# Two pairs of chunks per dense feed-forward stage with seven block products in place of eight

**Profile.** One profiled execution on the slowest core, in us unless ns is written; L12 is line 12 of the kernel. 1 busy time (PEld: TensorE's weight loads), 2 busy tenths in 40 slices (PEclk: granted clock), 3 DMA queues, 4 the chain that ended last, 5 costly groups with the idle time before them and its releaser, 6 DMA issues.

```text
span 2504.9 us, 32420 instructions
## 1 busy us (share of the span) xinstructions
PE 2464.2 (98%) x11829; PEld 2026.2 (81%) x11829; DVE 1765.5 (70%) x1752; ACT 1401.5 (56%) x1524; POOL 250.4 (10%) x319
## 2 busy tenths in 40 slices
PE   9999999999999999999999999999999999999998
PEld 7788877888888888888788788778888888888887
DVE  5855558889989999999755566875465566778544
ACT  5543455777777777777544455444444445554533
POOL 3100022000000000000240121000014110300000
PEclk9999999999999999999999999999999999999999
DMA  8455454999999999999675444355548634335551
GB/s 276 168 209 194 151 148 153 378 373 372 364 373 365 369 371 364 374 367 352 217 245 198 155 176 153 136 209 204 197 163 253 222 140 183 145 144 202 202 184 68
DMA packets 89641, 595.83 MB, mean 238 GB/s; under 512 B 11648, under 2 KB 11792, under 8 KB 22080
## 3 DMA queue, kind: packets, MB, share of 16 engines
q1 hardware_dynamic: 77760, 558.99, 59.6%
q0 software_dynamic: 11776, 35.43, 5.3%
HBM read 588.09 MB, written 6.29 MB: 237 GB/s over the span
## 4 chain that ended last, share of the span: by engine, by line
PE 85%; DVE 8%; ACT 3%; issue 2%; DMA 1%; POOL 1%; DVEq 0%; SPq 0%; POOLq 0%; ACTq 0%; PEldq 0%
PE pp L676 12%; PE pp L678 12%; PE pp L677 12%; PE pp L899 6%; PE pp L895 6%; PE pp L903 6%; PE acc L678 4%; PE acc L676 4%; PE acc L677 4%; PE acc L981 3%; PE acc L987 3%; PE acc L975 3%; DVE lo_a L2911 2%; PE tp L941 2%; PE tp L688 1%
## 5 line engine op out<-in xcount | busy, mean ns | idle before, releaser
L2372 DVE TENSOR_TENSOR lo_a<-raw_a,hi_a 128x2048 fp32r<-128x2048 f32 x282 | 647.0, 2295 | 124.4 <-ACT hi_a L1732 123.6
L676 PE MATMUL pp<-hi_a,uT_hi 128*128 128x512 f32 (+1 forms) x1444 | 575.6, 399 | 4.1 <-DVE rows L2385 1.3
L678 PE MATMUL pp<-hi_a,uT_lo 128*128 128x512 f32 (+1 forms) x1444 | 560.8, 388 | 0.0
L677 PE MATMUL pp<-lo_a,uT_hi 128*128 128x512 f32 (+1 forms) x1444 | 559.3, 387 | 0.0
L1732 ACT ACTIVATE hi_a<-raw_a 128x2048 fp32r<-128x2048 f32 x282 | 538.3, 1910 | 16.0 <-DMA raw_a<-in_moe_gu 13.4
L676 PEld LDWEIGHTS pp<-hi_a,uT_hi 128*128 128x128 f32 x1444 | 271.6, 188 | 60.3 <-DVE lo_a L2279 4.4
L678 PEld LDWEIGHTS pp<-hi_a,uT_lo 128*128 128x128 f32 x1444 | 271.2, 188 | 57.8
L677 PEld LDWEIGHTS pp<-lo_a,uT_hi 128*128 128x128 f32 x1444 | 272.1, 188 | 50.9
L1753 ACT ACTIVATE hi_b<-raw_b 128x2048 fp32r<-128x2048 f32 x115 | 220.3, 1915 | 34.9 <-PE acc L987 33.7
L2411 DVE TENSOR_TENSOR lo_c<-raw_b,hi_b 128x2048 fp32r<-128x2048 f32 x87 | 199.2, 2289 | 7.4 <-ACT hi_b L1753 6.6
L1671 ACT ACTIVATE hi_a<-raw_a 128x2048 fp32r<-128x2048 f32 (+1 forms) x104 | 190.9, 1875 | 22.8 <-PE pp L678 13.9
(11 more groups left out here) (324 smaller groups left out, 3570.3 us busy)
## 6 DMA issues: line engine op xcount, KB each, us to landing
raw_a<-in_moe_gu SPq DMA_DIRECT2D x176, 1024.0 KB, 7.2
raw_b<-in_moe_wd SPq DMA_DIRECT2D x88, 1024.0 KB, 7.4
raw_a<-in_ffn_w_gu SPq DMA_DIRECT2D x88, 1024.0 KB, 6.7
raw_a<-in_w_in SPq DMA_DIRECT2D x70, 1024.0 KB, 6.8
raw_b<-in_ffn_w_down SPq DMA_DIRECT2D x44, 1024.0 KB, 5.0
raw_a<-in_ffn_gu SPq DMA_DIRECT2D x22, 1024.0 KB, 6.6
raw_a<-in_w_out SPq DMA_DIRECT2D x16, 1024.0 KB, 5.9
raw_a<-in_w_branch SPq DMA_DIRECT2D x12, 1024.0 KB, 6.2
```

The costliest lines, as they stand in the source:

```text
L676: nc.tensor.matmul(out_ap, l_hi, r_hi, start=start, stop=False, skip_group_check=True)
L677: nc.tensor.matmul(out_ap, l_hi, r_lo, start=False, stop=False, skip_group_check=True)
L678: return nc.tensor.matmul(out_ap, l_lo, r_hi, start=False, stop=stop, skip_group_check=True)
L2372: ins = nc.vector.tensor_tensor(lo_a[:, slot, cs], raw_a[:, slot, cs], hi_a[:, slot, cs].bitcast(F32), ALU.subtract)
```

**Old kernel.**

| What | Before |
|---|---|
| time, median of 3 runs (lowest to highest) | 2507.77 us (2506.74 to 2508.34) |
| profiled execution: its own time / its span | 2506.69 us / 2504.9 us |
| busy PE / DVE / ACT / POOL, share of the span | 98% / 70% / 56% / 10% |
| PE's share of the chain that ended last | 85% (DVE 8%, ACT 3%, issue 2%) |
| DMA, mean over the span | 238 GB/s |
| mean granted TensorE clock | 0.998 of full speed |

**Reference program.**

```python
def swiglu(x, wg, wu, wd):                 # first block, layer 0
    return (jax.nn.silu(x @ wg) * (x @ wu)) @ wd

def swiglu_2(x, w_gu, w_down):             # second block, twice in each of two layers
    gate, up = jnp.split(x @ w_gu, 2, axis=-1)
    return (jax.nn.silu(gate) * up) @ w_down
...
y = swiglu_2(rmsnorm(h, ffn1_pre_g[l]), ffn1_w_gu[l], ffn1_w_down[l])
```

**Change tried.** In each of the five dense stages, chunks 3 and 4 and chunks 7 and 8 are done as a pair. Two token tiles, two halves of the depth of 1024 and two chunks make eight block products of 12 matmuls each; the pair uses seven products, of sums and differences of the blocks (Winograd's form of Strassen's scheme). DVE forms the four token sums once per stage (`sides`, split by `sides_high` and `sides_low`) and four weight sums per pair (`sum_in`). Seven weight blocks of 128x2048 are split per pair. ACT copies four partial products out of PSUM (`keep`), DVE adds them in (`joined`). The down product of chunk j-1 stands between the fifth and the sixth product, that of chunk j behind the seventh. The raw and split slots are reused block by block. The hardware loop of the dense stage is written out. The diff, cut to its core:

```diff
+PAIRED = (3, 7)
+SIDES_AT = max(0, PAIRED[0] - 4)
...
 def ffn_walk(eng, experts, a_side, b_side, head, tail, paired):
-                for r in range(2):
-                    both(a_side, b_side, Chunk(0, r), e, r + 1, e, r)
-                with eng.Fori(0, (N_FCH - 5) // 2) as i:
...
+                for j in range(N_FCH - 1):
+                    if j + 1 in PAIRED:
+                        paired(Chunk(0, j + 1), e, j + 1)
+                    elif j not in PAIRED:
+                        both(a_side, b_side, Chunk(0, j), e, j + 1, e, j)
...
 # TensorE
+                def product(bank, high, low, slot, deep, start=False):
...
+                    for kk in range(4):
+                        k = 4 * deep + kk
+                        mm = split3(bank, high(kk), low(kk), wh[:, :, k, :], wl[:, :, k, :], start and kk == 0, kk == 3)
+                    mm.then_inc(s_product, 1)
...
+                def paired(c, e, j):
...
+                    first, second, third = pp[:, 1, :], pp[:, 0, :], tp[:, (g0 + j + 1) % 2, :]
+                    pe.wait_ge(s_ppv, 2 * j + ppv0)
+                    pe.wait_ge(s_blocklo, done + 1)
+                    product(first, *of_tile(0, 0), own, 0, True)
+                    pe.wait_ge(s_blocklo, done + 2)
+                    pe.wait_ge(s_sidelo, n["ffn"] + 1)
+                    product(second, *of_sides(0), own, 1, True)
+                    pe.wait_ge(s_blocklo, done + 3)
+                    pe.wait_ge(s_kept, kept + 1)
+                    product(first, *of_sides(1), other, 0)
...
+                    product(second, *of_sides(3), own, 0)
...
+                    product(first, *of_sides(2), other, 1)
+                    down(Chunk(0, j - 1), e, j - 1).then_inc(s_bused, 1)
+                    pe.wait_ge(s_blocklo, done + 6)
+                    product(third, *of_tile(0, 1), own, 1, True)
+                    turn(c)
+                    pe.wait_ge(s_blocklo, done + 7)
+                    pe.wait_ge(s_kept, kept + 4)
+                    product(first, *of_tile(1, 1), other, 0)
...
+                    down(c, e, j).then_inc(s_bused, 1)
+                    turn(c.next(), True)
...
 # ScalarE
+                def paired(c, e, j):
...
+                    keep(kept_1, 1, 1)
+                    hi_hidden(before)
+                    block_high(own, 0, block_of(raw_a, own, 1))
+                    keep(kept_5, 0, 2)
...
+                    keep(kept_6, 1, 3)
+                    block_high(own, 1, block_of(raw_a, other, 1))
+                    joined_silu(kept_6, 0, 1, True)
+                    sum_high(other, 0, block_of(raw_a, other, 0), 4)
+                    keep(kept_7, 1, 5)
...
+                    joined_silu(kept_1, 0, 3, False)
...
+                    hi_next(c, 0)
...
+                    hi_next(c, 1)
...
 # VectorE
+                def sides():
...                                                     # nine operations of 128x512 or less
+                def before_pair(c, j):
...
+                    block_low(own, 0, block_of(raw_a, other, 0), 1)
+                    sum_in(block_of(whole_a, own, 1), block_of(raw_a, other, 0), block_of(raw_a, own, 0))
+                    sum_in(block_of(raw_a, own, 0), block_of(raw_a, own, 0), block_of(raw_a, own, 1))
...
+                def paired(c, e, j):
...
+                    hidden(before, e)
+                    dve.wait_ge(s_sum_in, n["sums"] + 2)
+                    sum_in(block_of(raw_a, other, 0), block_of(raw_a, other, 0), block_of(raw_a, own, 0))
+                    block_low(own, 1, block_of(whole_a, own, 1), 2)
+                    block_low(other, 0, block_of(raw_a, other, 0), 4)
+                    turned(before)
+                    block_low(own, 0, block_of(raw_a, own, 1), 5)
+                    block_low(other, 1, block_of(raw_a, own, 0), 3, True)
+                    lo_b_rows(before)
+                    sum_in(block_of(raw_a, other, 0), block_of(raw_a, other, 0), block_of(raw_a, other, 1))
...
+                    nc.vector.tensor_tensor(kept_6, pp[:, 0, :], kept_6, ALU.add).then_inc(s_joined, 1)
+                    block_low(own, 1, block_of(raw_a, other, 1), 6)
+                    joined_hidden(kept_6, 0, rows[:, 0, FCH:2 * FCH], 2 * j + 1, True)
...
+                    nc.vector.tensor_tensor(kept_7, kept_7, kept_5, ALU.add).then_inc(s_joined, 1)
+                    joined_hidden(kept_7, 1, rows[:, 1, FCH:2 * FCH], 2 * j + 2, True)
+                    block_low(other, 0, block_of(raw_a, other, 0), 7, True)
+                    lo_b_rows(c)
...
+                    nc.vector.tensor_tensor(kept_1, tp[:, (g0 + j + 1) % 2, :], kept_1, ALU.add).then_inc(s_joined, 1)
+                    turned(c)
+                    joined_hidden(kept_1, 0, pT[:, 0, 0, :], 2 * j + 3, False)
...
+                    lo_next(c, 0)
...
+                    lo_next(c, 1)
```

More of the change, by code:

```diff
@@ L201, in program @@
             pass
+        with nc.sbuf_tensor("before_mixed", [P, TT, D], F32) as _, nc.sbuf_tensor("mixed_rows", [P, TT, D_IN], F32R) as mixed_rows:
+            pass
         t = sb("t", [P, TT, D])
@@ L205, in program @@
         hi_a = sb("hi_a", [P, 2, 4096], F32R)
+        with nc.sbuf_tensor("whole_a", [P, 2, 4096], F32) as whole_a:
+            pass
         lo_a = sb("lo_a", [P, 2, 4096], F32R)
@@ L247, in program @@
         pre_q = stat[:, 154:156]
+        pre_minus = stat[:, 156:158]
         half_pow = stat[:, 20:28]
@@ L303, in put, with mixed, block_of @@
             return (hT_hi, hT_lo)[odd][:, 3, :]
+        def mixed(part, which):
+            return mixed_rows[:, part, 512 * (which + 1):512 * (which + 2)]
+        def block_of(tile, slot, deep):
+            return tile[:, slot, :].rearrange("p (g c) -> p g c", g=2)[:, :, 1024 * deep:1024 * (deep + 1)]
+        kept_1 = pT[:, 1, :, :].rearrange("p t k -> p (t k)")
+        kept_5 = sc[:, 0, :, :].rearrange("p t k -> p (t k)")
+        kept_6 = sc[:, 1, :, :].rearrange("p t k -> p (t k)")
+        kept_7 = qkT[:, 0, :]
         acc = ctx.enter_context(nc.psum_tensor("acc", [P, 4, 512], F32))
@@ L419, in program @@
         s_mixed = sem("s_mixed")
+        s_sides = sem("s_sides")
+        s_sidehi = sem("s_sidehi")
+        s_sidelo = sem("s_sidelo")
+        s_sum_in = sem("s_sum_in")
+        s_blockhi = sem("s_blockhi")
+        s_blocklo = sem("s_blocklo")
+        s_product = sem("s_product")
+        s_kept = sem("s_kept")
+        s_joined = sem("s_joined")
         s_out = sem("s_out")
@@ L450, in wide, with ffn_walk @@
             return w[:, KD * cols:KD * (cols + n)]
-        def ffn_walk(eng, experts, a_side, b_side, head, tail):
+        def ffn_walk(eng, experts, a_side, b_side, head, tail, paired):
             head()
@@ L523, in is_last_rows, with is_before_sums @@
             return is_last(e) and isinstance(j, int) and j == N_FCH - 1
+        def is_before_sums(experts, c):
+            return experts == 1 and c.rest + 3 in PAIRED
         def both(a_side, b_side, c, ea, ja, eb, jb):
@@ L616, in expert @@
                         else:
-                            if experts > 1:
-                                side_b(c, e, N_FCH - 2 + r)
+                            side_b(c, e, N_FCH - 2 + r)
                             if ahead:
                                 ahead(r)
-                            if experts == 1:
-                                side_b(c, e, N_FCH - 2 + r)
                 if experts == 1:
-                    expert(0, 0, 0, True)
+                    for j in range(N_FCH - 2):
+                        c = Chunk(0, j)
+                        if j in PAIRED:
+                            side_b(c, 0, j)
+                            side_a(c, 0, j + 2)
+                        else:
+                            both(c, 0, j, 0, j + 2)
+                    n["a"] = a0 + N_FCH
+                    for j in range(N_FCH - 2, N_FCH):
+                        if ahead:
+                            ahead(j - N_FCH + 2)
+                        side_b(Chunk(0, j), 0, j)
                 else:
@@ L932, in gate_up, with turn @@
                         mm.then_inc(s_pp, TT // tiles)
-                def turn(c):
+                def turn(c, behind=False):
                     bank = 0 if sparse else (g0 + c.rest) % 2
@@ L940, in turn @@
                             at = (kk * tiles + tt) * P
-                            mm = nc.tensor.transpose(tp[:, bank, at:at + P],
-                                                     rows[:, tt, FCH + kk * P:FCH + (kk + 1) * P], ident[:, :])
+                            src = pT[:, 0, tt, :] if behind else rows[:, tt, FCH:2 * FCH]
+                            mm = nc.tensor.transpose(tp[:, bank, at:at + P], src[:, kk * P:(kk + 1) * P], ident[:, :])
                     mm.then_inc(s_tps, 1)
@@ new lines, in of_tile, with of_sides @@
+                def of_tile(tt, deep):
+                    ts = slice(tt * P, (tt + 1) * P)
```

(217 more changed lines are left out.)

2 lines of the change are left out of this document (added).

**Estimate beforehand.** The prediction took TensorE to bound the dense stages. Two times 2.1 us less 0.6 us per stage, over five stages, gave about 17 us less: 2491 us, range 2480 to 2506 us.

**Effect.** About level: a run takes 0.36% more time than it did.

The changed kernel takes 2515.47 us (median of 10 runs, 2512.57 to 2521.71) against 2507.36 us (10 runs, 2504.93 to 2509.75) before: ratio 1.0036, 95% interval 1.0027 to 1.0044. It is 8 us slower, where 17 us faster was forecast.

A forecast was written before the change was run, and what follows sets the result against it.

The forecast's parts named there:

- The direction: Whole kernel: forecast faster, 2491 us; chance of faster by over 0.2% 0.74, slower by over 0.2% 0.13.
- priced every large VectorE operation at 2.2 us: Pairs: a 128x2048 VectorE operation takes 2.2 us; eleven per pair where two chunks had four, about 15 us more.
- The size: Each pair: of the 2.7 us of matmuls left out, 2.1 us was entered as kept in the stage sum.
- leaving out the eighth product: Each pair on TensorE: 12 matmuls fewer, 2.7 us; ten pairs make 27 us, the most that can be gained.
- VectorE's chain from the first kept product to the low part of chunk j+2: Pair's end: nine large operations (20 us) and some 5 us of small ones, ending at 37.7 us.
- the loss by this chain: Pair's end: chain ends at 37.7 us, TensorE free at 37.2 us, so 0.5 us of the 2.7 us is lost.
- The sum: Dense stages: two times 2.1 us less 0.6 us per stage; five stages give about 17 us.
- The opening: Stage's opening: token sums, some 5 us of VectorE work, may hold the first transposes back by 0.5 us.
- The other side: Slower kernel: VectorE's chain over by 4 us a pair, late weights or waits; 13 us net lost, 2521 us; slower 0.13.

**Why the forecast was wrong.**

**The direction: GpSimd was left out.** The forecast took VectorE's and ScalarE's load from a window of the first dense stage, where GpSimd is idle, priced every large VectorE operation at 2.2 us, and gave all five stages the same price, with no term for GpSimd. In two of the five, ffn1 of each layer of the second block, GpSimd adds a mask to attention biases eight times, and where a large VectorE operation (128x2048) is held by such an addition it lasts up to 1.7 us longer (4.00 us in place of 2.28 us). The 2.2 us were even read in one of these stages, at 1305.98 us of the trace before, but between two additions (at 1302.58 and 1310.52 us). In the kernel before, VectorE was idle for 15.4 of the 33.60 us of two such chunks and took this up: with the additions taken out the kernel before ran 2507.74 us against 2507.35 us. In the changed kernel VectorE works for 30.11 of a pair's 32.89 us, next to nothing takes it up, and TensorE waits: the first pairs of those two stages lost 3.6 and 5.2 us in place of gaining, part of it by a lower granted clock behind the waits. GpSimd's additions are the main cause of the slower kernel: with its eight additions in each of the two stages taken out the changed kernel took 2505.56 us in place of 2515.47 us. The Trainium skill has the rule, in the page "SBUF — State Buffer", section "Who interferes with whom": a VectorE instruction with two inputs in SBUF contends with a GpSimd instruction that reads SBUF, and issue order decides which of the two waits. The trace agrees on the contention: a sum of two SBUF tensors took 4.00 us beside an addition of 1.30 us, and 2.28 us without it. On the order it does not settle the matter: by the recorded starts that sum began at 1907.06 us, 0.55 us ahead of the addition, and yet it was the one that became longer.

**The size: a pair keeps 0.7 to 1.1 us, not 2.1 us.** That leaving out the eighth product saves 2.7 us of matmuls a pair was right: 120 matmuls left the profile. That VectorE's chain from the first kept product to the low part of chunk j+2 ends the pair was right too, and it is what binds: when, with GpSimd's additions left out, two of the pair's weight sums were halved, each pair became some 1.07 us shorter, 10.7 us over ten pairs, and the kernel 13.5 us faster (2492.09 us in place of 2505.56 us). ScalarE has a part in its end, since VectorE waits 1.32 us there for a high part. The term that was mis-sized is the loss by this chain, put at 0.5 us a pair; it measured 2.0 us, or 1.6 us in the first stage. By TensorE's starts the down product of chunk j begins 0.9 us late, behind VectorE's low hidden part, the next gate and up 0.7 us late, behind the low part of chunk j+2, and small gaps make 0.4 us. So undisturbed pairs gained 0.7 us (one 0.4 us), or 1.1 us in the first stage, where silu and product carry no scale and are 0.06 to 0.09 us shorter each (a likely reason, not shown by a run). From the end of chunk j-1's gate and up, the forecast had the next gate and up start after 37.7 us, against 39.7 us before; TensorE's starts show 38.3 us (first stage) and 38.7 us (third stage) against 39.4 us. Over ten pairs that is some 13 us of the forecast 21 us. The sum was loose besides: 2.7 less 0.5 is 2.2 and not 2.1 us, the 0.5 us for the token sums was entered as 0.6 us, and five stages of two times 2.1 less 0.6 us make 18 and not 17 us; together this moves the forecast by under 3 us.

**The opening.** The token sums, which hold back a stage's first transposes, were put at 0.6 us a stage. They cost 0.6 us in the first stage and 1.0 us in three others, and 2.1 us in the stage where a GpSimd addition met them. Right in kind, short by some 1.6 us over five stages where nothing collides.

**The other side was named with the wrong mechanism.** For a slower kernel the forecast had VectorE's chain run over by 4 us in all pairs, from late weights or waits in its fixed order. The overrun came, larger, but in two pairs, and from a third engine.

Together: without the collision the kernel is level with the one before (ratio 0.9993, interval 0.9982 to 1.0004). The 27 us of matmuls saved were paid for with 154 us more of large VectorE operations (70 of them at 2.2 us from start to start), so that ten pairs gained 7.5 us and the five openings took 4.6 us of it. With the collision the kernel is 8 us slower.

**What to carry to other kernels.**

When work is moved onto an engine with slack, count what else uses up that slack, in every stage in which the change acts, and look at all engines' columns there: a neighbour's operation that cost nothing measurable here while its victim was idle for nearly half of the time cost 9.9 us once the victim was busy for nine tenths of it. Saving matmuls by sums of blocks pays only as far as the sums and splits fit beside the matmuls that are left; compare busy time with the stretch, engine by engine, and then follow the longest chain.

**What the runs showed of the hardware.**

A hold between VectorE and GpSimd is not seen as a wait: the instruction itself gets longer. It goes both ways: GpSimd's addition, 1.30 us alone, lasted 2.76 us and 3.25 us in the fourth dense stage of the changed kernel, beside busy VectorE. The second of these, with the VectorE operation that kept its usual length:

```profile
1956.18 2.29 DVE L2608 TENSOR_TENSOR lo_b<-raw_b,x_hi 128x2048 fp32r<-128x2048 f32 x1 [2.89 <-ACT x_hi L1850]
1956.38 3.25 POOL L3657 TENSOR_TENSOR bias<-bias,mask 128x512 f32<-128x512 f32 x1 [0.60 <-DMA bias<-in_rpb_rows]
```

Here VectorE began 0.2 us ahead and GpSimd's addition became longer; in the pair shown above VectorE began 0.55 us ahead and became longer itself. So the recorded starts, of which GpSimd's are rough, do not tell which of the two is held. The same form with two durations in one timeline is the mark to look for.

TensorE's clock added to the loss, in three places of the profiled execution, each behind a wait of TensorE for VectorE. Behind the wait of 2.0 us at the second stage's opening, the windows view of the kernel after has the granted clock at 0.66 of full speed on the mean of 5 us, that is partly at the lower of its levels, 1.2 GHz:

```profile
1245.00:1250.00 5.00, 3.92 (x18) 2.91 (x16) 4.67 (x7) 0.11 (x1) 2.36 (x3) 1.00 1.01 291
1250.00:1255.00 5.00, 4.12 (x14) 3.34 (x15) 1.92 (x3) 5.00 (x7) 0.28 (x1) 0.66 1.02 393
```

PE was idle for 1.1 us of the first 5 us and for 0.9 us of the second, and the gate and up there took 12.58 us in place of 11.0 us. The two disturbed pairs have such a stretch each, one behind a wait of 2.0 us for `hT_lo` and one behind a wait of 2.7 us for `lo_a`:

```profile
1299.42:1306.54 7.12, 7.12 (x24) 5.76 (x25) 5.20 (x4) 3.76 (x3) 2.56 (x5) 0.76 0.94 380
...
1920.24:1932.85 12.61, 12.61 (x48) 10.25 (x49) 12.46 (x6) 7.26 (x7) 9.29 (x11) 0.86 0.45 122
```

The first is a down product that takes 5.53 us in undisturbed pairs, the second four block products that take 11.0 us there: 1.6 us lost in each of the three places, 4.8 us in all. No such stretch is in the dense stages of the changed kernel without GpSimd's additions; what they would have cost without the falls of the clock was not measured apart.
